# First rows turned by a scaled diagonal, a/b weights stationary, x in two transfers, router parts moved to VectorE

### What is the reference?

```python
def rms_norm(x, gain):
    y = xf * lax.rsqrt(jnp.mean(xf * xf, axis=-1, keepdims=True) + NORM_EPS) * gain
...
def gated_deltanet(xn, w_in, conv_w, a_log, dt_bias, o_norm, w_out):
    proj = xn @ w_in
    qkv = jax.nn.silu(causal_depthwise_conv(proj[..., :GDN_QKV_DIM], conv_w)).astype(jnp.float32)
...
    a = proj[..., GDN_QKV_DIM + GDN_VALUE_DIM:GDN_QKV_DIM + GDN_VALUE_DIM + GDN_HEADS].astype(jnp.float32)
    bb = proj[..., GDN_QKV_DIM + GDN_VALUE_DIM + GDN_HEADS:].astype(jnp.float32)
...
    beta = jax.nn.sigmoid(bb)
    g = -jnp.exp(a_log.astype(jnp.float32)) * jax.nn.softplus(a + dt_bias.astype(jnp.float32))
...
def hierarchical_moe(xn, w_group, b_group, w_expert, b_expert, w_gate, w_up, w_down):
    gprob = jax.nn.softmax((xf @ w_group + b_group).astype(jnp.float32), axis=-1)
    gp, gidx = lax.top_k(gprob, 1)
    elog = (xf @ w_expert + b_expert).astype(jnp.float32).reshape(t_, MOE_GROUPS, MOE_EXPERTS_PER_GROUP)
    elog_sel = jnp.take_along_axis(elog, gidx[:, :, None], axis=1)[:, 0]
    ev, eidx = lax.top_k(elog_sel, MOE_TOP_K)
...
        hh = jax.nn.silu(hg) * hu * cw[:, :, None]
        y = y + jnp.einsum("tef,efd->td", hh, w_down[gi])
```

### Which lines change?

The first norm of each layer (norms 0 and 3) no longer writes a scaled copy of the rows. VectorE multiplies the identity by the inverse root, and TensorE multiplies the raw rows by this diagonal, which turns and scales in one product. x comes in two transfers, one for each token tile, and the first gain and the first projection weights are issued ahead of the convolution's and the a/b weights; the q and k halves of a projection chunk have a semaphore each. Three products of 512 columns on a tile of ones are put ahead of the first norm. The a/b product keeps its weights stationary, moves into the list after eight products, and its 16 rows of result are turned back. In the router, the low parts move from GpSimd to VectorE (one pass, scale and subtract), one of the high parts from ScalarE to VectorE, and the first expert of each layer reads `xs` itself. Each pair's down weights are loaded after the gate and up weights of the pair behind it. Several semaphores are merged.

```diff
     pairs = NH // 2
-    fill(12)
+    fill(8)
+    plan.append(("ab", 0, 0))
+    fill(4)
+    plan.append(("ab_turn", 0, 0))
+    fill(8)
     plan.append(("cum", 0, 0))
     fill_to(6)
     plan.append(("silu", 0, 0))
...
         conv_w = scr[:, 2688:2784].rearrange("p (t n) -> p t n", t=CONV)
+        diag = scr[:, 2048:2304].rearrange("p (c n) -> p c n", c=TT)
+        ab_cols = scr[0:2 * NH, 2304:2560]
         o_sum = scr[:, 2784:2800].rearrange("p (n c i) -> p n c i", c=TT, i=2)
...
+        def wait_keys(eng, name):
+
+            eng.wait_ge(sem(f"k_landed{CHUNKS[name]}"), 16 * (int(name[2]) // 2 + 1))
...
-                for dst, src in chunk_parts(name):
-                    sp.dma_start(dst, src).then_inc(sem(f"chunk_landed{CHUNKS[name]}"), 16)
+                for n, (dst, src) in enumerate(chunk_parts(name)):
+                    sp.dma_start(dst, src).then_inc(sem(("chunk_landed", "k_landed")[n] + str(CHUNKS[name])), 16)
...
-                load_pair(layer, 3, 0, NE * layer + 1, NE * layer + 2)
+                load_pair_gu(layer, 3, 0, NE * layer + 1)
                 with sp.Fori(0, 2) as i:
                     for j in range(4, 10):
                         before = i * 12 + (NE * layer + 2 * (j - RING_PAIRS))
-                        load_pair(layer, i * 6 + j, j % RING_PAIRS, before + 1, before + 2)
-
-            sp.dma_start(h[:, :, :], x[0].rearrange("(c p) d -> p c d", p=P)).then_inc(sem("x_landed"), 16)
+                        load_pair_gu(layer, i * 6 + j, j % RING_PAIRS, before + 1)
+                        load_pair_d(layer, i * 6 + (j - 1), (j - 1) % RING_PAIRS, before)
+                load_pair_d(layer, PAIRS - 1, (PAIRS - 1) % RING_PAIRS, NE * layer + 2 * (PAIRS - RING_PAIRS))
+
+            for c in range(TT):
+                sp.dma_start(h[:, c, :], x[0].rearrange("(c p) d -> p c d", p=P)[:, c, :]
+                             ).then_inc(sem(f"x_landed{c}"), 16)
 
             first, small = sem("first_landed"), sem("small_landed")
 
             def load_gain(i, g):
-                sp.dma_start(gains[:, i, :], g.rearrange("(p k) -> p k", k=KT)).then_inc(small if i else first, 16)
+                sp.dma_start(gains[:, i, :], g.rearrange("(p k) -> p k", k=KT)
+                             ).then_inc(small if i else sem("gain_landed"), 16)
 
             load_gain(0, attn_norm[0])
+            load_chunk("qk0")
...
-                pool.wait_ge(sem("norm_rstd"), 2 * n + 2)
                 pool.wait_ge(sem("logits_done"), layer + 1)
-                for c in range(TT):
-                    pool.wait_ge(sem("xh_gather"), TT * layer + c + 1)
-                    whole = region[:, D * c:D * c + D].rearrange("p (k q) -> p k q", k=KT)
-                    link(pool.tensor_scalar(whole, h[:, c, :].rearrange("p (q k) -> p k q", k=KT),
-                                            rstd[:, c:c + 1], None, ALU.mult))
-                    pool.tensor_tensor(xl_part[:, c], whole, xh_part[:, c].bitcast(F32), ALU.subtract
-                                       ).then_inc(sem("xl_gather"), 1)
-                pool.wait_ge(sem("xl_gather"), TT * layer + 2)
-
-                pool.memset(xs[:, :, SLOTS:], 0.0).then_inc(sem("pad_set"), 1)
-                pool.wait_ge(sem("pad_set"), layer + 1)
+                link(pool.memset(xs[:, :, SLOTS:], 0.0))
                 pool.wait_ge(sem("xs_act"), 4 * layer + 4)
                 pool.wait_ge(sem("xs_dve"), 4 * layer + 4)
                 pool.wait_ge(sem("routed"), layer + 1)
@@ -589,6 +598,8 @@
                     pool.tensor_copy(xe[:, buf, :, :], xs[:, :, bass.ds(at, CAP)]).then_inc(sem("xe_ready"), 1)
 
                 for e in range(RING):
+                    if e == 2:
+                        pool.wait_ge(sem("xe_ready"), NE * layer + 1)
                     window(e, e % 2, NE * layer + e - 1 if e >= 2 else None)
...
@@ ScalarE
+                elif name == "ab":
+                    act.wait_ge(sem("start_done"), 2)
+                    act.activation(ab_cols, bank[5][0:2 * NH, 0:T], ACT.Copy).then_inc(sem("decay_act"), 1)
...
-                for c in range(TT):
-                    act.activation(xh_part[:, c], h[:, c, :].rearrange("p (q k) -> p k q", k=KT), ACT.Copy,
-                                   scale=rstd[:, c:c + 1]).then_inc(sem("xh_gather"), 1)
-                act.wait_ge(sem("group_shift"), layer + 1)
-                act.activation(rt[:, 2, :, 0:NG], rt[:, 1, :, 0:NG], ACT.Exp).then_inc(sem("group_exp"), 1)
+                act.activation(xh_part[:, 1], h[:, 1, :].rearrange("p (q k) -> p k q", k=KT), ACT.Copy,
+                               scale=rstd[:, 1:2]).then_inc(sem("high_act"), 1)
...
@@ TensorE
-                m = (0, 3).index(n) + 1
-                turn_tiles(n, lambda c, k: xh[:, c, k, :], ((sem("xh_dve"), m), (sem("xh_act"), m)))
+                for c in range(TT):
+                    pe.wait_ge(sem("diag_ready"), TT * (0, 3).index(n) + c + 1)
+                    for k in range(KT):
+                        col = T * (k % 2) + P * c
+                        ins = pe.matmul(bank[k // 2][:, col:col + P], h[:, c, k:D:KT], diag[:, c, :],
+                                        start=True, stop=True)
+                        if c == 1 and k % 2:
+                            ins.then_inc(sem("norm_flip"), 1)
...
+            pe.wait_ge(sem("mask_set"), 6)
+            for _ in range(WARM):
+                pe.matmul(bank[7][:, :], ones[:, :], ones[:, :].unsqueeze(1).broadcast_to([P, 4, P]),
+                          start=True, stop=True)
             pe.wait_ge(sem("mask_set"), 10)
             norm_flip(0)
-            pe.wait_ge(sem("first_landed"), 5 * 16)
-            pe.transpose(bank[4][:, 0:96], conv_rows, ident[0:96, 0:96]).then_inc(sem("start_done"), 1)
-            for c in range(TT):
-                for k in range(KT):
-                    if c == 0:
-                        wait_turned(0, k)
-                    ins = pe.matmul(bank[5][:, 16 * c:16 * c + 16], xT[:, k, P * c:P * c + P], w_ab[:, k, :],
-                                    start=(k == 0), stop=(k == KT - 1))
-            ins.then_inc(sem("start_done"), 1)
...
+                    if j == 0:
+                        wait_turned(0, k)
                     if k == 0:
                         wait_chunk(pe, source)
+                        if 8 <= ct < 16:
+                            wait_keys(pe, source)
                         if j >= 2:
...
+                elif name == "ab":
+
+                    pe.wait_ge(sem("first_landed"), 4 * 16)
+                    pe.transpose(bank[4][:, 0:96], conv_rows, ident[0:96, 0:96]).then_inc(sem("start_done"), 1)
+                    for k in range(KT):
+                        ins = pe.matmul(bank[5][0:2 * NH, 0:T], w_ab[:, k, :], xT[:, k, :],
+                                        start=(k == 0), stop=(k == KT - 1))
+                    ins.then_inc(sem("start_done"), 1)
+                elif name == "ab_turn":
+
+                    pe.wait_ge(sem("decay_act"), 1)
+                    for c in range(TT):
+                        ins = pe.transpose(bank[6][:, 64 + 16 * c:80 + 16 * c], ab_cols[:, P * c:P * c + P],
+                                           ident[0:2 * NH, 0:2 * NH])
+                    ins.then_inc(sem("start_done"), 1)
...
-                pe.wait_ge(sem("xs_dve"), 4 * layer + 4)
-
-                def gate_up(x, g, e1, fills, used):
+
+                def gate_up(x, g, e1, fills, used, direct=False):
 
 
                     s = 2 * g + x
                     pe.wait_ge(sem(f"expert_gu{s}"), fills * 32)
-                    pe.wait_ge(sem("xe_ready"), e1)
+                    if not direct:
+                        pe.wait_ge(sem("xe_ready"), e1)
                     if used is not None:
                         pe.wait_ge(sem("hh_ready"), used)
                     w = gu_slot(s).rearrange("p a (k f) -> p a k f", k=KT)
                     for k in range(KT):
+                        if direct:
+                            pe.wait_ge(sem("xs_act" if k % 2 == 0 else "xs_dve"), 4 * layer + k // 2 + 1)
+                        rows = xs[:, k, 0:CAP] if direct else xe[:, x, k, :]
                         for a in range(2):
-                            ins = pe.matmul(bank[4 + x][64 * a:64 * a + 64, 0:FE], xe[:, x, k, :], w[:, a, k, :],
+                            ins = pe.matmul(bank[4 + x][64 * a:64 * a + 64, 0:FE], rows, w[:, a, k, :],
                                             start=(k == 0), stop=(k == KT - 1), skip_group_check=True)
                     ins.then_inc(sem("gu_done"), 1)
...
-                    gate_up(0, g, 2 * q + 1, fill(b), 2 * q - 1 if q else None)
+                    gate_up(0, g, 2 * q + 1, fill(b), 2 * q - 1 if q else None, direct=(b == 0))
...
@@ VectorE
-            def norm_apply(n):
-                dve.wait_ge(sem("norm_rstd"), 2 * n + 1)
```

(121 more changed lines are left out.)

30 lines of the change are left out of this document (5 added, 25 removed).

### Where does the old version spend its time?

One profiled execution on the slowest core, in us unless ns is written; L12 is line 12 of the kernel. 1 busy time (PEld: TensorE's weight loads), 2 busy tenths in 40 slices (PEclk: granted clock), 3 DMA queues, 4 the chain that ended last, 5 costly groups with the idle time before them and its releaser, 6 DMA issues.

```text
span 1004.2 us, 14204 instructions
## 1 busy us (share of the span) xinstructions
PE 935.8 (93%) x5297; PEld 602.5 (60%) x5297; DVE 367.8 (37%) x855; ACT 267.2 (27%) x533; POOL 105.2 (10%) x165
## 2 busy tenths in 40 slices
PE   5999898998978999999998979999889999999986
PEld 5887787766545555555554458864565555555542
DVE  2474747336255222222223220442722222222233
ACT  2233333322142221222212134551322122221221
POOL 5000000000042000000000000220510000000000
PEclk9999999999997999999999989999799999999999
DMA  9805200322093899999999864100368999999901
GB/s 301 320 24 169 84 1 1 136 85 84 1 371 132 316 421 420 420 421 421 422 421 366 323 238 166 55 1 31 137 251 336 422 421 420 422 422 422 394 27 42
DMA packets 60133, 247.70 MB, mean 247 GB/s; under 512 B 10704, under 2 KB 19632, under 8 KB 35376
## 3 DMA queue, kind: packets, MB, share of 16 engines
q1 hardware_dynamic: 60080, 246.98, 61.9%
HBM read 245.92 MB, written 1.05 MB: 246 GB/s over the span
## 4 chain that ended last, share of the span: by engine, by line
PE 83%; DVE 8%; ACT 5%; issue 2%; POOL 1%; DMA 1%; POOLq 0%; DVEq 0%; ACTq 0%
PE bank L1256 23%; PE bank L1283 11%; PE bank L909 10%; PE bank L1294 7%; PE bank L939 6%; PE bank L1162 3%; PE bank L1078 2%; PE bank L952 2%; PE bank L1014 2%; PE bank L1027 2%; PE bank L1023 2%; PE bank L1268 2%; PE bank L1226 2%; PE bank L882 1%; PE bank L1265 1%
## 5 line engine op out<-in xcount | busy, mean ns | idle before, releaser
L1256 PE MATMUL bank<-moe_w,scr 128*64 128x256 f32 x1408 | 163.1, 386 | 5.2 <-POOL scr L589 5.2
L1256 PEld LDWEIGHTS bank<-moe_w,scr 128*64 128x64 f32 x1408 | 103.8, 139 | 68.0 <-issue 25.1
L939 PE MATMUL bank<-xT,wring 128*128 128x256 f32 x384 | 94.1, 388 | 0.0
L1762 DVE SCALAR_TENSOR_TENSOR xh_part<-bank,row_w,xh_part 128x512 fp32r<-128x512 f32 x64 | 48.1, 751 | 111.4 <-PE bank L1294 68.7
L1283 PE MATMUL bank<-moe_w,scr 128*64 128x512 f32 x352 | 84.3, 599 | 4.5 <-DVE xh_part L1762 3.2
L909 PE MATMUL bank<-wring,xT 128*128 128x512 f32 x192 | 84.6, 602 | 0.0
L810 ACT ACTIVATE scr<-bank 64x256 f32<-64x256 f32 x64 | 24.0, 375 | 219.0 <-PE bank L1256 219.0
L589 POOL COPY scr<-region 128x512 f32 x64 | 39.4, 615 | 393.0 <-PE bank L1256 363.9
L1294 PE MATMUL bank<-xh_part 128*128 128x512 f32 x256 | 77.3, 424 | 2.3 <-DVE xh_part L1762 2.3
L827 ACT ACTIVATE xh_part<-bank,row_w 128x512 fp32r<-128x512 f32 x64 | 44.0, 688 | 121.9 <-PE bank L1283 63.8
L939 PEld LDWEIGHTS bank<-xT,wring 128*128 128x128 f32 x384 | 71.0, 196 | 8.2 <-issue 0.2
(11 more groups left out here) (270 smaller groups left out, 1207.1 us busy)
## 6 DMA issues: line engine op xcount, KB each, us to landing
moe_w<-in_moe_w_gate_dram SPq DMA_DIRECT2D x44, 1024.0 KB, 15.8
moe_w<-in_moe_w_up_dram SPq DMA_DIRECT2D x44, 1024.0 KB, 17.9
moe_w<-in_moe_w_down_dram SPq DMA_DIRECT2D x44, 1024.0 KB, 13.1
wring<-in_moe_w_gate_dram SPq DMA_DIRECT2D x20, 1024.0 KB, 17.2
wring<-in_moe_w_up_dram SPq DMA_DIRECT2D x20, 1024.0 KB, 19.2
xT<-in_moe_w_down_dram SPq DMA_DIRECT2D x10, 1024.0 KB, 11.6
wring<-in_moe_w_down_dram SPq DMA_DIRECT2D x10, 1024.0 KB, 13.7
wring<-in_gdn_w_in_dram SPq DMA_DIRECT2D x8, 1024.0 KB, 12.9
```

The lines of the kernel that those rows point to most:

```text
L939: ins = pe.matmul(bank[j % 2][:, 0:T], chunk(source)[:, k, col:col + P], xT[:, k, :], start=(k == 0), stop=(k == KT - 1))
L1256: ins = pe.matmul(bank[4 + x][64 * a:64 * a + 64, 0:FE], xe[:, x, k, :], w[:, a, k, :], start=(k == 0), stop=(k == KT - 1), skip_group_che ...
L1762: dve.scalar_tensor_tensor(out=y_low, in0=bank[7][:, :], scalar=row_w[:, x:x + 1], in1=y_high[:, a, :].bitcast(F32), op0=ALU.mult, op1=ALU ...
```

### What were the times without the change?

| what | us |
|---|---|
| profiled execution, its own time | 1005.88 |
| its span | 1004.2 |
| TensorE busy | 935.8 (93%) |
| VectorE busy | 367.8 (37%) |
| ScalarE busy | 267.2 (27%) |
| GpSimd busy | 105.2 (10%) |
| mean granted TensorE clock over the span | 0.974 |
| granted clock from 9 to 34 us, in each of 15 stretches | 1.00 |
| granted clock from 300 to 305 us | 0.50 |
| chain of waits, 10.12 to 12.28: ScalarE's scaled copy of the second token tile | 2.16 |
| transfer of x, from issue to landing | 5.1 |
| router of the first layer, VectorE's longest small operations: L1660, L1680, L1681, L1690 (first of two) | 1.30, 2.14, 2.03, 2.31 |

### What did the forecast say?

The prediction took TensorE to bound the kernel, running at half pace or waiting at three places. Gains of 8 us at the start, 21 in the routers and 1.5 at the second layer's first norm, about 30, gave 978 us, 970 to 989.

### What happened to the run time?

Run time went down by 2.3%.

The changed kernel takes 984.79 us (median of 4 executions, 982.53 to 985.81) against 1007.27 us (median of 4) of the kernel before: ratio 0.9773, 95% interval 0.9747 to 0.9799, or 22.5 us less. The profiled execution took 984.82 us, its span is 983.1 us (before 1005.88 and 1004.2), so the traces differ by 21.1 us.

A forecast was written before the change was run, and what follows sets the result against it.

The forecast's parts named there:

- GpSimd stretches four VectorE operations, about 7 us: Router, each layer: VectorE operations run long while GpSimd scales and subtracts; four such stretches hold about 7 us.
- 1.4 us of VectorE work ahead of the decisions and as much behind: Router, each layer: work taken from GpSimd adds about 1.4 us on VectorE before the decisions, as much after, partly hidden.
- The end of the gather: Router, each layer: with GpSimd's work gone and TensorE keeping its pace, the gather should end 6 us earlier.
- The first expert reads directly, 2.6 us, and about 1.5 us of slow pace: After the gather, each layer: direct reading closes a 2.6 us wait, and that stretch's slow pace costs some 1.5 us less.
- The a/b product saves 3.2 us: Start: with stationary weights, eight products of 0.44 us replace the a/b product's 6.69 us, 3.2 us less.
- If the wide products raise the pace early, 2.7 us: Start: if the added wide products raise TensorE's pace early, the first twelve products take 2.7 us less.
- The scaled copy goes, less what diagonal products cost over transposes, 2 to 3 us: Start: the 2.16 us scaled copy and GpSimd's wait go, less the extra cost of diagonal products: 2 to 3 us gained.
- slower case: Whole kernel: added VectorE work costs 3 us a layer, half-pace diagonal products eat the start's gain; 1014 us, slower chance 0.01.
- the second layer's first norm: First norm of the second layer: the change there gives 1.5 us.
- The expert loop: Expert stage after the routers: it keeps its pace, since its chain shows no wait on a transfer.

### Why was the prediction right on the router and wrong on the start?

The forecast was 978 us, 970 to 989, from a sum of 30 us; measured were 984.79 us and 22.5 us. The direction and the place of most of the gain were right. One step failed, one named the wrong cause, and one term of the routers was mis-sized.

**The main cause of the gain: the two routers.** Between the traces 18.6 of the 21.1 us come from the two stretches from the end of a mixer to the steady experts (8.6 and 10.1 us; 21 were forecast). Two parts of the change carry them: the low parts' work on GpSimd no longer holds up VectorE's decisions, for which TensorE had waited 4.9 us in the first router, and the first expert no longer waits for GpSimd's copy (2.6 us). With the low parts put back on GpSimd alone the kernel took 991.57 us, 6.8 us more than the change, and the two stretches were 4.5 and 5.0 us longer. With the first expert put back behind GpSimd's copy alone it took 991.32 us, 6.5 us more, and they were 5.7 and 2.1 us longer. In the stretches that is 17.3 us; in the whole times, where other stages scatter too, 13.3 us. The two parts were not put back together.

**"GpSimd stretches four VectorE operations, about 7 us": right.** Without GpSimd's work the four were 6.9 us shorter in all. A VectorE operation on two tensors took 2.14 us while GpSimd subtracted, 0.23 us without GpSimd's work, and 2.14 us again when that work was put back. The Trainium skill, "SBUF — State Buffer", in its summary of rules for kernel authors, says that when VectorE has two inputs in SBUF and GpSimd reads SBUF, the second to issue is blocked until the first has finished. GpSimd's subtraction agrees: it ended at 294.92, the blocked operation at 295.00. GpSimd's scaling does not, and here the measurement decides: the operation issued at 295.04 ended at 297.07, while the scaling ran until 298.73.

**"1.4 us of VectorE work ahead of the decisions and as much behind": the term was mis-sized.** A pass of the low parts takes 2.07 us and not 1.4, so the four passes hold 2.7 us more. They read every eighth column of the rows; read in adjacent columns a pass took 1.28 us, and each router was 1.9 us shorter. The end of the gather, forecast 6 us earlier in each layer, came 4.5 and 5.8 us earlier, 1.7 us too little. The rest of the 2.4 us by which the routers missed 21 is in the sum itself: its parts (6, 2.6 and 1.5 us) make 10.1 us a layer, and it counted 10.5.

**"The first expert reads directly, 2.6 us, and about 1.5 us of slow pace": right.** Behind the gather the change gained 4.0 and 4.3 us, where 4.1 were forecast. The wait put back was 3.0 us. Whether the slow pace comes with it is not fixed: in the first layer the clock fell on the experts (96 records in 13.47 us), in the second it did not (10.58 us).

**"The a/b product saves 3.2 us": right. "If the wide products raise the pace early, 2.7 us": right in size by luck, since another cause brought it.** The product went from 6.69 to 3.56 us, 3.1 us less, and the first projection products from 0.67 to 0.43 us each. The wide products that the change adds for it have no part in this: without them the kernel took 985.91 us, within the interval, and the first projection products ran at 0.43 us all the same, behind 7.89 us of products with the diagonal.

**"The scaled copy goes, less what diagonal products cost over transposes, 2 to 3 us": the step that failed.** The turned rows came 1.1 us later than before (15.41 against 14.29), not 2 to 3 us earlier, although the first token tile had landed 1.2 us earlier (4.75 against 5.95). The cost of the diagonal products was set too low. A diagonal product takes its weights from every eighth column of the raw rows, and each load then lasts 0.335 us (0.312 to 0.338 over all 64 loads of the two norms, though the clock stood at both levels); 32 records took 7.86 us. With adjacent columns the load lasted 0.192 us, the records 3.81 us, and all that follows was 4.1 us earlier: the rows would have been turned at 11.28, 3.0 us earlier than before, the size forecast. The prediction had named the products at half pace in its slower case, but its sum left them out. With the scaled copies and transposes put back, the kernel took 981.07 us, not told apart from the change: that form turns the rows 2.7 us earlier than the diagonal (12.67), and loses 1.2 us of it again to the lower clock behind the wait for the copy. The same term made the second layer's first norm give nothing, where 1.5 us were forecast: from the last sum into the rows to the second block of products it takes 15.05 us, and took 14.56 before. The Trainium skill, "SBUF — State Buffer", in its specifications, gives SBUF lines of 16 bytes and a penalty where each access goes to a new line. Eight float32 columns are 32 bytes, and the two strided readers that were compared agree (0.335 against 0.192 us, 2.07 against 1.28 us); the transposes of the same strided rows, with loads of 0.20 us, show no such price.

**What the sum left out.** The lead over the kernel before, 4.0 us at 41 us, shrank to 3.0 us at 165 us, where the granted clock read 0.57 over four microseconds, behind four in which TensorE was busy for 1.85 us. Each of the other six traces of changed forms has such a stretch in the first mixer, near 110 or 165 us, and loses 1.0 to 1.1 us by it (the one with two of them 1.9 us). The one trace of the kernel before has none, though TensorE has the same gap there (1.84 us busy of four, from 165 to 169). Whether the change brings it or the scatter of the clock is open.

**The expert loop** kept its pace, as forecast: the lead was 11.5 us at its beginning and 11.5 us at its end (549.64 before, 538.12 after).

So the shortfall of 9.4 us in the trace (21.1 of 30.5) is the start with 5.0 us (4.1 of it the strided weights, 1.0 the stretch at 165 us), the second norm with 2.1 and the routers with 2.4. What stays open is whether the scaled copies or the strided diagonal are better by a few microseconds (981.07 against 984.79 us; the intervals overlap). The two transfers of x, the new order of the down weights and the moved high part were not put back one by one.

### What carries over to other kernels?

When an operation is replaced by one of another kind, cost it with the access pattern it will really have: a stride that costs a transpose nothing can set the pace of a product's weight loads. A small VectorE operation that takes ten times its sibling of the same form may be waiting for GpSimd, as here, and moving GpSimd's work to VectorE can pay although VectorE is on the critical path. Before adding work to raise TensorE's clock, look whether the useful work that comes next does it anyway.

### What did the runs show of the hardware that was not expected?

- The strided weight loads did not follow the clock. The diagonal products took 7.86 us behind the wide products, 7.89 us on an engine that had been idle, and 7.90 us in the second layer, where the granted clock read 0.50 for part of them. Transposes of the same strided rows had loads of 0.20 us (median), two fifths shorter.
- A GpSimd pass with one tensor in holds a two-input VectorE operation for about its first half: 1.36 us for one issued 0.77 us into a pass of 3.88 us, 2.03 us for one issued 0.13 us into a pass of 3.82 us. One issued 3.0 us into the first of these passes took its usual 0.23 us. (GpSimd's spans are rough in the profile.)
- The granted clock reads 1.00 also in the first microseconds, where the pace says otherwise: this is the window from 3 to 4 us after, and the weight loads around it (start us, busy us, engine, line).

```profile
3.00:4.00 1.00, 1.00 (x2) 0.43 (x2) 0.00 (x0) 0.00 (x0) 0.00 (x0) 1.00 0.99 360
```

```profile
4.46 0.34 PEld L927 LDWEIGHTS bank<-ones 128*128 128x128 f32 x1 [0.52 <-issue]
5.12 0.19 PEld L927 LDWEIGHTS bank<-ones 128*128 128x128 f32 x1 [0.32 <-issue]
```

The loads go from 0.34 to 0.19 us at about 5 us. At the head of a kernel the duration of a known operation tells the clock better than the column.
